# Delta rule in a two-block decoder: the 64x64 inverse and its transpose in opposite partition halves, masked products, whole copies from PSUM

**Trace summary.** One profiled execution on the slowest core, in us unless ns is written; L12 is line 12 of the kernel. 1 busy time (PEld: TensorE's weight loads), 2 busy tenths in 40 slices (PEclk: granted clock), 3 DMA queues, 4 the chain that ended last, 5 costly groups with the idle time before them and its releaser, 6 DMA issues.

```text
span 877.9 us, 16717 instructions
## 1 busy us (share of the span) xinstructions
PE 866.3 (99%) x7298; PEld 801.8 (91%) x7298; DVE 623.9 (71%) x763; ACT 485.4 (55%) x584; POOL 40.1 (5%) x64
## 2 busy tenths in 40 slices
PE   9999999998999999999999999999999999999997
PEld 8998999998989999999989888999989999999976
DVE  6889587798958855569878897886565655455455
ACT  6667633747438744467767653767545443443344
POOL 6000050000000000000000000131000000000000
PEclk9999999999999999999999999999999999999999
DMA  8956210424208975569985454363366665555511
GB/s 247 306 166 210 90 52 3 145 98 156 96 1 322 374 273 183 192 245 365 357 282 198 158 171 145 98 208 120 106 192 215 217 192 192 192 181 181 202 61 48
DMA packets 89449, 158.85 MB, mean 181 GB/s; under 512 B 7464, under 2 KB 61216, under 8 KB 85408
## 3 DMA queue, kind: packets, MB, share of 16 engines
q1 hardware_dynamic: 88144, 154.90, 52.1%
q10 hardware_dynamic: 1232, 2.88, 0.9%
HBM read 155.67 MB, written 2.10 MB: 180 GB/s over the span
## 4 chain that ended last, share of the span: by engine, by line
PE 90%; DVE 6%; ACT 2%; issue 1%; DMA 1%; DVEq 0%; ACTq 0%
PE ps L1102 10%; PE ps L1107 10%; PE ps L1103 10%; PE ps L1169 8%; PE ps L1175 8%; PE ps L1170 8%; PE ps L1642 4%; PE ps L1637 4%; PE ps L1638 4%; PE ps L1386 3%; PE ps L1731 2%; PE ps L1733 2%; PE ps L1732 2%; DVE w_lo L1949 2%; PE ps L1831 1%; ACT w_hi L569 1%
## 5 line engine op out<-in xcount | busy, mean ns | idle before, releaser
L1949 DVE TENSOR_TENSOR w_lo<-raw,w_hi 128x2048 fp32r<-128x2048 f32 (+2 forms) x148 | 333.5, 2259 | 134.1 <-ACT w_hi L569 133.0
L569 ACT ACTIVATE w_hi<-raw 128x2048 fp32r<-128x2048 f32 (+2 forms) x148 | 277.4, 1880 | 84.2 <-PE ps L1175 30.7
L1102 PE MATMUL ps<-h_hi,w_hi 128*128 128x256 f32 x688 | 169.3, 286 | 0.0
L1103 PE MATMUL ps<-h_lo,w_hi 128*128 128x256 f32 x688 | 167.2, 283 | 0.0
L1102 PEld LDWEIGHTS ps<-h_hi,w_hi 128*128 128x128 f32 x688 | 131.7, 191 | 1.6 <-issue 0.9
L1103 PEld LDWEIGHTS ps<-h_lo,w_hi 128*128 128x128 f32 x688 | 131.9, 192 | 0.3
L1169 PE MATMUL ps<-w_hi,h_hi 128*128 128x512 f32 (+1 forms) x240 | 94.5, 394 | 0.1
L1170 PE MATMUL ps<-w_hi,h_lo 128*128 128x512 f32 (+1 forms) x240 | 92.6, 386 | 0.0
L1107 PE MATMUL ps<-h_hi,w_lo 128*128 128x256 f32 x688 | 91.0, 283 | 0.0
L1107 PEld LDWEIGHTS ps<-h_hi,w_lo 128*128 128x128 f32 x688 | 86.3, 192 | 0.0
L1637 PE MATMUL ps<-w_hi,arena_rounded 128*128 128x256 f32 x320 | 78.7, 285 | 0.2
(11 more groups left out here) (478 smaller groups left out, 1372.7 us busy)
## 6 DMA issues: line engine op xcount, KB each, us to landing
raw<-in_w_in SPq DMA_DIRECT2D x35, 1024.0 KB, 5.3
raw<-in_w_exp_up SPq DMA_DIRECT2D x16, 1024.0 KB, 5.1
raw<-in_w_exp_down SPq DMA_DIRECT2D x16, 1024.0 KB, 5.0
raw<-in_w_exp_gate SPq DMA_DIRECT2D x15, 1024.0 KB, 5.6
raw<-in_w_ffn_gate SPq DMA_DIRECT2D x11, 1024.0 KB, 5.3
raw<-in_w_ffn_up SPq DMA_DIRECT2D x11, 1024.0 KB, 5.3
raw<-in_w_ffn_down SPq DMA_DIRECT2D x11, 1024.0 KB, 4.9
raw<-in_w_out SPq DMA_DIRECT2D x8, 1024.0 KB, 5.2
```

What stands on the lines that cost most here:

```text
L569: act.activation(w_hi[:, j % SPL, 0:kt * n], raw[:, j % RAW, 0:kt * n], ACT.Copy).then_inc(w_high, 1)
L1102: pe.matmul(o, hi[:, k, cols[c]], a_hi[:, k, :], start=begins(c, k), stop=False)
L1103: pe.matmul(o, hi[:, k, cols[c]], a_lo[:, k, :], start=False, stop=False)
L1949: dve.tensor_tensor(w_lo[:, j % SPL, 0:kt * n], raw[:, j % RAW, 0:kt * n], w_hi[:, j % SPL, 0:kt * n].bitcast(F32), sub).then_inc(w_ready, 1)
```

**Old kernel.**

| | us |
|---|---|
| time, median of 3 runs | 879.48 |
| lowest to highest | 879.45 to 879.51 |
| profiled execution: span from its first to its last instruction | 877.9 |
| PE busy in the span | 866.3 (99%) |
| DVE busy | 623.9 (71%) |
| ACT busy | 485.4 (55%) |
| POOL busy | 40.1 (5%) |

**Computes.**

```python
decay = jnp.exp(jnp.where(incl, G[..., :, None] - G[..., None, :], -jnp.inf))
kk = jnp.einsum("bhnid,bhnjd->bhnij", kc, kc)
a_mat = jnp.where(strict, bc[..., :, None] * kk * decay, 0.0) + jnp.eye(CHUNK, dtype=jnp.float32)
rhs = jnp.concatenate([vc * bc[..., None], kc * (bc * jnp.exp(G))[..., None]], axis=-1)
sol = lax.linalg.triangular_solve(a_mat, rhs, left_side=True, lower=True, unit_diagonal=True)
u, w = sol[..., :dv], sol[..., dv:]
qk = jnp.einsum("bhnid,bhnjd->bhnij", qc, kc) * decay
...
def step(state, xs):
    u_n, w_n, q_n, qk_n, k_n, gl_n = xs
    v_new = u_n - jnp.einsum("bhck,bhkv->bhcv", w_n, state)
    o_n = jnp.einsum("bhck,bhkv->bhcv", q_n, state) + jnp.einsum("bhij,bhjv->bhiv", qk_n, v_new)
    state = state * gl_n[..., None, None] + jnp.einsum("bhck,bhcv->bhkv", k_n, v_new)
    return state, o_n
```

**Modification.**

- The mask of a level is now the level's block plus the diagonal (`keep_c`), and the matrix is held with its sign turned and the identity added (`a_t`), by a signed decay factor `dec_below` that DVE makes ahead of the scores. The product of a level, masked on its way out of PSUM by DVE, is then I - L inv; the next inverse and its transpose come whole out of one matmul each, and ACT copies them. No correction is subtracted any more.
- `inv` stays in the partition half of its chunk; `inv_t` and `prod` lie in the opposite half. The start makes `inv_t` anew in that half with 32 further matmuls. The two updates of a head are issued in turns, head by head and half by half.
- POOL builds the new masks at the start of the kernel and clears `state`; it cuts no levels any more.

```diff
@@ -240,13 +240,15 @@
         gate = view(6868, 16, S)
         q_dec, q_dec_t = view(13012, NT, 512), view(17108, NT, 4, P)
         g_mask, dec, a_t, qk_t = (view(first, NT, HEADS, CHUNK) for first in (10964, 11988, 13012, 18900))
-        lev = view(10964, NT, HEADS, CHUNK), view(9940, NT, HEADS, CHUNK)
+        dec_below = view(9940, NT, HEADS, CHUNK)
         inv, inv_t, prod = (view(14036 + 1024 * n, NT, HEADS, CHUNK) for n in range(3))
         v_new, o_tok = view(16084, NT, 512), view(4784, NT, 512)
         w_t, faded = view(11988, 3, 4, CHUNK), view(12756, 4, HD)
         state = view(8916, 2, 4, P)
         upto_c, after_c, ident_c = (view(18132 + 64 * n, CHUNK) for n in range(3))
-        lvl_c = view(18324, len(C_LEVELS), CHUNK)
+        keep_c = view(18324, len(C_LEVELS), CHUNK)
+        minus_c = view(18708, CHUNK)
+        keep = view(13012, len(C_LEVELS), P)
         sq = view(14036, NT, DM)
         o_sq = view(5808, NT, 512)
         rt1, rt2 = view(19924, 10, 32), view(20244, 10, 32)
@@ -526,21 +528,33 @@
                                    channel_multiplier=-1).then_inc(s_const, 1)
             pool.wait_ge(s_const, 6 + len(LEVELS))
+            for n, s in enumerate(C_LEVELS):
+                if n:
+                    blocks = P // (2 * s)
+                    m = keep[:, n, :].rearrange("p (b h r) -> p b h r", b=blocks, h=2)
+                    pool.memset(m[:, :, 1, :], 0.0)
+                    step(pool.memset(m[:, :, 0, :], 1.0))
+                    step(pool.affine_select(out=keep[:, n, :], in_=keep[:, n, :], compare_op=ALU.is_ge,
+                                            fill=0.0, base=-s, pattern=[[-2 * s, blocks], [0, 2 * s]],
+                                            channel_multiplier=1))
+                    step(pool.affine_select(out=keep[:, n, :], in_=keep[:, n, :], compare_op=ALU.is_ge,
+                                            fill=0.0, base=2 * s - 1, pattern=[[2 * s, blocks], [0, 2 * s]],
+                                            channel_multiplier=-1))
+                step(pool.affine_select(out=keep[:, n, :], in_=keep[:, n, :] if n else lvl[:, 0, :],
+                                        compare_op=ALU.not_equal, fill=1.0, base=0, pattern=[[-1, P]],
+                                        channel_multiplier=1))
             for c in range(2):
                 rows_c = at_chunk(c)[1]
                 pool.tensor_copy(upto_c[rows_c], upto[rows_c, rows_c])
                 pool.tensor_copy(after_c[rows_c], after[rows_c, rows_c])
                 pool.tensor_copy(ident_c[rows_c], ident[rows_c, rows_c]).then_inc(s_const, 1)
-                pool.tensor_copy(lvl_c[rows_c], lvl[rows_c, 0:len(C_LEVELS), rows_c]).then_inc(s_const, 1)
+                pool.tensor_copy(keep_c[rows_c], keep[rows_c, :, rows_c]).then_inc(s_const, 1)
+            pool.wait_ge(s_const, 10 + len(LEVELS))
+            pool.tensor_tensor(minus_c, ident_c, upto_c, ALU.subtract).then_inc(s_const, 1)
             pool.wait_ge(s_const, N_CONST)
-            pool.wait_ge(s_at, 2)
-            for n in range(2, len(C_LEVELS)):
-                for t in range(NT):
-                    if n >= 3:
-                        pool.wait_ge(s_prod_ps, 2 * (n - 3) + t + 1)
-                    pool.tensor_tensor(lev[n % 2][:, t], a_t[:, t], mid(lvl_c[:, n, :], HEADS),
-                                       ALU.mult).then_inc(s_lev, 1)
+            pool.wait_ge(s_dps, 1)
+            pool.memset(state, 0.0).then_inc(s_zero, 1)
             pool.wait_ge(s_rrep, 1)
             for c in range(8):
@@ -752,13 +766,19 @@
             gate_out(GATE, 0, gate, s_gate_ev)
             for t in range(NT):
                 act.wait_ge(s_inv0_ps, t + 1)
-                act.activation(inv[:, t].rearrange("p a b -> p (a b)"), bank(t), ACT.Copy).then_inc(s_inv0_ev, 1)
+                act.activation(inv[:, t].rearrange("p a b -> p (a b)"), bank(t), ACT.Copy).then_inc(s_invd, 1)
+            for t in range(NT):
+                act.activation(inv_t[:, t].rearrange("p a b -> p (a b)"), bank(2 + t), ACT.Copy).then_inc(s_inv, 1)
             for n in range(1, len(C_LEVELS)):
+                if n < len(C_LEVELS) - 1:
+                    for t in range(NT):
+                        act.wait_ge(s_dinv, 2 * (n - 1) + t + 1)
+                        act.activation(inv[:, t].rearrange("p a b -> p (a b)"), bank(2 + t),
+                                       ACT.Copy).then_inc(s_invd, 1)
                 for t in range(NT):
-                    act.wait_ge(s_prod_ps, 2 * (n - 1) + t + 1)
-                    if n >= 2:
-                        act.wait_ge(s_dinv, 2 * (n - 2) + t + 1)
-                    act.activation(prod[:, t].rearrange("p a b -> p (a b)"), bank(t), ACT.Copy).then_inc(s_prod, 1)
+                    act.wait_ge(s_dinv, 2 * (n - 1) + t + 1)
+                    act.activation(inv_t[:, t].rearrange("p a b -> p (a b)"), bank(4 + t),
+                                   ACT.Copy).then_inc(s_inv, 1)
                 if n == 2:
                     act.activation(z_tok[:, :, Z_Z:Z_Z + 512], z_tok[:, :, Z_Z:Z_Z + 512],
                                    ACT.Silu).then_inc(s_zs, 1)
@@ -1378,45 +1398,67 @@
                 m.then_inc(s_kkqk, 1)
             gate_chunk(GATE, 1, s_gate_ev, range(3))
-            def of_heads(o, t, left, right):
+            def start_of_inverse(t):
                 for h in range(HEADS):
                     for b in range(2):
-                        rows_c = at_chunk(b)[1]
-                        m = pe.matmul(by_head(o, rows_c, h), left[rows_c, t, h, :], right(rows_c, h),
+                        here, there = at_chunk(b)[1], at_chunk(1 - b)[1]
+                        pe.matmul(by_head(bank(t), here, h), inv_t[here, t, h, :], ident_c[here, :],
+                                  start=True, stop=True)
+                        m = pe.matmul(by_head(bank(2 + t), there, h), ident_c[here, :], inv_t[here, t, h, :],
                                       start=True, stop=True)
-                return m
+                m.then_inc(s_inv0_ps, 1)
+
+            def product(t):
+
+                for h in range(HEADS):
+                    for b in range(2):
+                        here, there = at_chunk(b)[1], at_chunk(1 - b)[1]
+                        m = pe.matmul(by_head(bank(t), there, h), a_t[here, t, h, :], inv[here, t, h, :],
+                                      start=True, stop=True)
+                m.then_inc(s_prod_ps, 1)
+
+            def next_inverse(t):
+
+                for h in range(HEADS):
+                    for b in range(2):
+                        here, there = at_chunk(b)[1], at_chunk(1 - b)[1]
+                        pe.matmul(by_head(bank(2 + t), here, h), inv_t[there, t, h, :], prod[there, t, h, :],
+                                  start=True, stop=True)
+                        m = pe.matmul(by_head(bank(4 + t), there, h), prod[there, t, h, :],
+                                      inv_t[there, t, h, :], start=True, stop=True)
+                m.then_inc(s_dinv, 1)
+
+            def last_inverse(t):
+
+                for h in range(HEADS):
+                    for b in range(2):
+                        here, there = at_chunk(b)[1], at_chunk(1 - b)[1]
+                        m = pe.matmul(by_head(bank(4 + t), here, h), prod[there, t, h, :],
+                                      inv_t[there, t, h, :], start=True, stop=True)
+                m.then_inc(s_dinv, 1)
             for t in range(NT):
                 pe.wait_ge(s_inv0, t + 1)
-                of_heads(bank(t), t, inv_t, lambda rows_c, h: ident_c[rows_c, :]).then_inc(s_inv0_ps, 1)
+                start_of_inverse(t)
             for n in range(1, len(C_LEVELS)):
                 for t in range(NT):
-                    if n == 1:
-                        pe.wait_ge(s_inv0, t + 3)
-                    else:
-                        pe.wait_ge(s_lev, 2 * (n - 2) + t + 1)
-                    if n == 1:
-                        pe.wait_ge(s_inv0_ev, t + 1)
-                    else:
-                        pe.wait_ge(s_invd, 2 * (n - 2) + t + 1)
+                    pe.wait_ge(s_invd, 2 * (n - 1) + t + 1)
+                    if n >= 2:
                         pe.wait_ge(s_prod, 2 * (n - 2) + t + 1)
-                    of_heads(bank(t), t, lev[n % 2],
-                             lambda rows_c, h: inv[rows_c, t, h, :]).then_inc(s_prod_ps, 1)
+                    product(t)
                 gate_chunk(GATE, 1, s_gate_ev, (n + 2,))
                 if n == 1:
                     pe.wait_ge(s_at, 2)
                 for t in range(NT):
                     pe.wait_ge(s_prod, 2 * (n - 1) + t + 1)
-                    if n >= 2:
-                        pe.wait_ge(s_inv, 2 * (n - 2) + t + 1)
+                    pe.wait_ge(s_inv, 2 * (n - 1) + t + 1)
                     if n < len(C_LEVELS) - 1:
-                        of_heads(bank(2 + t), t, inv_t,
```

(56 more changed lines are left out.)

**Forecast.** TensorE was taken to bound the kernel between 103 and 141 us; -7.7 (levels) + 2.1 (head) + 2.0 (tail) + 0.3 (Silu) = -3.3 us gave 876.2 us, between 873.6 and 879.6 us.

**Effect.** About level: a run takes 0.18% more time than it did.

The changed kernel takes 881.35 us (median of 11 runs, 879.83 to 883.10), the kernel before 879.59 us (median of 11). The ratio is 1.0018, 95% interval 1.0011 to 1.0026: slower by 1.6 us by the ratio (1.8 us by the medians), where 3.3 us less had been forecast.

A forecast was written before the change was run, and what follows sets the result against it.

The forecast's parts named there:

- The issue in turns round four quadrants: Levels of the inverse: 64 update matmuls per level at 30 ns, not 60, save 1.9 us each, together 7.7 us.
- one run of 64 score matmuls: Score matmuls at L1377, 64x64 fp32 round all four quadrants: about 63 take 1.87 us, 30 ns each.
- The head: Ahead of the inverse: two decay factors on DVE, 1.22 us each, delay the scores' product about 2.1 us; TensorE waits.
- the start itself: Start of the inverse, before the levels: twice the matmuls at half the pitch, so it costs the same.
- The tail: After the last update: ACT copies the inverse before gate copy and weight rounding (1.90 us); new values about 2.0 us later.
- VectorE's masks and rope fit in a level: In the levels: DVE loses its subtractions, so masked products and rope should just fit in 4.8 us.
- a level of 4.8 us: Forecast length of one level of the inverse after the change, against 5.75 us before.
- The 0.3 us for ScalarE's Silu: Between two levels: ACT's Silu may hold TensorE 0.3 us.

**Why the prediction was wrong.**

It forecast 876.2 us, faster by 3.3 us; the kernel became slower, from 879.59 to 881.35 us (ratio 1.0018, 95% interval 1.0011 to 1.0026), and by 1.7 us in the profiled executions.

**The main cause.** The issue in turns round four quadrants was to save 7.7 us of matmul time, and the levels of the inverse became only 3.3 us shorter, because TensorE ran out of instructions. Each 64x64 fp32 matmul is four records in the trace, two weight loads and two matmuls; at the pace of 30 ns a matmul, 256 records are used up in 1.9 us. Where no data was being loaded, a block of 256 came every 3.3 to 3.9 us: the fetch begins 0.6 to 1.6 us after the boundary between two blocks, takes 0.9 to 1.4 us, and its first instruction starts 1.3 to 1.4 us after it has ended. The changed kernel shows four gaps, each at a boundary of blocks, 256 or 512 records from the next. From start to start they are 4.4 us, and 7.7 - 4.4 = 3.3 us is what was saved.

Three further kernels bear this out. In all of them the rounding of weights, one decay factor and a weight load were moved out of the way, and the clock stayed up. With the turns the kernel took 875.74 us; with the turns undone and all else the same, the gaps were gone and it was only 2.1 us slower (877.87 us). With the turns kept, and 2.7 us of the gate projection's matmuls left out of the levels, the last update began only 0.5 us earlier, and the gaps had grown by 2.0 us.

**The step that failed first: the pace of a short run taken for that of a long one.** The forecast read 30 ns a matmul from one run of 64 score matmuls and took it for all four levels, 1.9 us saved in each. The pitch itself was read rightly: the updates run at 29 ns a matmul in the changed kernel, as the score matmuls before. But those were 64 matmuls alone, 256 records, just one block, between stretches that used instructions more slowly. Each of the four levels has 96 matmuls and six wide ones, 396 records and a few for semaphores, and at 3.6 us a block that is 5.6 us a level, not 4.8. In the kernel with rounding, decay factor and load moved a level took 5.6 us; in the changed kernel, with the load in the way, 5.9 us. The kernel before used up 256 records in 3.8 to 4.8 us; it stood close to this limit without touching it. The Trainium skill, "TensorE: Matmul & The Clock Gate", section "Part 3: Packing small matmuls — row/col tiling", says that tiles in different parts of the array run concurrently. The trace agrees: 29 ns a matmul on four quadrants, 60 ns on two in the kernel before.

**The longest gap has a second part.** A weight load of 1 MB fell into the same stretch. The fetch that the gap waited for began 2.59 us after its boundary; with the load held back, 1.24 us after it, and the gap fell from 2.00 to 0.91 us. In the median time of the kernel this was not clear of noise (880.76 against 881.35 us, with overlapping intervals); executions with the same mean clock of 0.997 were about 1.4 us apart.

**The head was right in size.** Two decay factors in front of the scores' product were priced at 2.1 us, and the first update of level 1 began 1.83 us later. Of this 1.5 us are the later start of the inverse; the start itself, which was to cost the same as before, took 0.3 us more, since TensorE waited for VectorE again at the second tile. In two kernels that both had the weight load held back, the one that also made the second factor only behind the start of the inverse began it 1.1 us earlier, but its last update only 0.2 us earlier: waits at the instruction blocks took the rest.

**The tail was right in size, and its consequence was missed.** The rounding of weights in front of the first new values was priced at 2.0 us and cost 1.71 us. Not foreseen was what the idle TensorE then does to its clock: busy for 2.38 us of the 4 us from 140 to 144 us, it was granted half its clock for the next 3.4 us, and the first products with the state took 3.45 us in place of 1.96, another 1.6 us. With that rounding moved behind the new values, both were gone: 878.15 us against 881.35, which is 3.2 us, about what the two cost. The clock does not fall every time. Of the eleven runs of the changed kernel the three with a mean granted clock of 0.999 or more took 879.83 to 880.42 us, the seven with 0.996 or 0.997 took 880.82 to 882.36 us (one with 0.998 took 883.10 us, more than its clock explains).

**Small steps.** That VectorE's masks and rope fit in a level held: no piece of the chain in the levels waits for VectorE, which was busy for 15.1 of their 23.6 us. The levels were longer than forecast, though, so a level of 4.8 us was not put to the test. The 0.3 us for ScalarE's Silu was not seen; the product behind it began as soon as the update was over. The sum of what was measured is +1.83 - 3.30 + 1.71 + 1.61 = +1.85 us.

**What stays open.** Why a fetch begins 0.6 us after one boundary and 1.6 us after another with no other transfer on the way was not settled; together these delays decide whether a gap is 0 or 1 us, and they may be a part of the spread of the changed kernel's times. Nor is it known what decides whether a wait costs the clock. Of three kernels in which TensorE was busy for 3.88 or 3.89 us of the same 5.7 us around the start of the inverse, the clock fell behind it in the profiled execution of one.

**What to carry to other kernels.**

Where many small matmuls are packed into the array, count their instructions as well as their pitch: here 256 records of TensorE per 3.6 us could be kept up, 14 ns each, so that wide matmuls set between the small ones were almost free. Gaps of kind "issue" where nothing is waited for, a multiple of 256 records apart and 1.2 to 1.6 us behind the end of a transfer of kind "instruction", are the sign of it. Before an operation of another engine is put in front of the first link of a recurrence, price the wait together with the clock that TensorE may lose in it.

**What the runs showed of the hardware that was not expected.**

- TensorE's instructions came in transfers of 16,384 bytes, one per 256 records, each begun only after the boundary of the block before. At 48 to 60 ns a matmul they kept up, but for one gap of 0.5 us during a weight load; at 29 ns they did not.
- A 1 MB weight load delayed such a fetch from 1.24 to 2.59 us behind its boundary (2.82 us in another kernel).
- 18 wide matmuls, 2.7 us of TensorE's time, could be added to the levels for 0.5 us.
- TensorE's clock fell to half for 3.4 us after 4 us in which it was busy for 2.38. In another kernel it fell after 5.7 us with 3.88 us busy, while in two more, with 3.88 and 3.89 us busy in the same stretch, it stayed at full speed.
